# A two-block transformer on one core: an earlier copy, an earlier scaling, and splits moved within their stages

## What was changed

Four things are moved. ScalarE copies the second sums of a chunk's first tile before the second cast for the next tile, not after the third. In plain tiles VectorE scales the up bank by the norm root while ScalarE computes silu, and multiplies once after it, where it multiplied twice. In layer 1's first feed-forward stage six of the eight rows of the previous layer's final norm are done in plain tiles 1 to 3, not before the additions of the down product; and the first part of the split of chunk 1's first weights goes ahead of that tile's block sums. At the ends of stages VectorE splits the rows before it adds their squares, and both before the split of a down panel; on ScalarE the next stage's first weights are cast before row 5 and after row 7.

```diff
 # ScalarE, seven_tiles
                     if j > first:
                         first_copy_of(l, f, j)
+                    else:
+                        second_copy_of(l, f, j)
                     if more:
                         block_first(l, f, j + 1, 1)
                     if j > first:
                         seven_silu(l, f, j - 1)
                     if more:
                         block_first(l, f, j + 1, 2)
-                    second_copy_of(l, f, j)
+                    if j > first:
+                        second_copy_of(l, f, j)
 # ScalarE, end of ffn
                 for k in range(KD):
-                    if k in (1, 3):
+                    if k in (1, 3, 5):
                         act.wait_ge(down_done, down_at(l, f, c, k) + 1)
-                        split_down(l, f, c, k + 3)
+                        if k < 5:
+                            split_down(l, f, c, k + 3)
+                        else:
+                            after_ffn(l, f, 0)
                     ...
-                    if k in (5, 7):
-                        after_ffn(l, f, (k - 5) // 2)
+                after_ffn(l, f, 1)
 # VectorE, plain_tile
                 dve.tensor_tensor(silu[:, b, :], bank[2 * b][:, :], rstd, ALU.mult).then_inc(gate_scaled, 1)
+                dve.tensor_tensor(hid_full[:, b, :], bank[2 * b + 1][:, :], rstd, ALU.mult).then_inc(pair_free, 1)
+                dve.drain()
                 dve.wait_ge(silu_ready, g + 1)
-                dve.tensor_tensor(hid_full[:, b, :], silu[:, b, :], bank[2 * b + 1][:, :], ALU.mult).then_inc(pair_free, 1)
-                dve.drain()
-                dve.tensor_tensor(hid_full[:, b, :], hid_full[:, b, :], rstd, ALU.mult).then_inc(hid_whole, 1)
+                dve.tensor_tensor(hid_full[:, b, :], silu[:, b, :], hid_full[:, b, :], ALU.mult).then_inc(hid_whole, 1)
+                if 0 < j < PLAIN - 1:
+                    norm_rows(l, f, j)
                 ...
                 hid_second(l, f, j)
                 if j == PLAIN - 1:
+                    norm_rows(l, f, j)
                     split_down(l, f, 0, 4)
+            def norm_rows(l, f, j):
+                if f == 1 and l:
+                    for d in (2 * j - 2, 2 * j - 1):
+                        norm_row(d)
 # VectorE, first_add
-                if f == 1 and l:
+                if f == 1 and l and d >= 2 * PLAIN - 2:
                     last = norm_row(d)
 # VectorE, ffn
-                    if j == 2:
-                        for b in (N1, T3, N2):
-                            operand_second(...)
+                    for b in (N1, T3) if j == 2 else (N2,) if j == 3 else ():
+                        operand_second(...)
                 ...
+                block_second(l, f, PLAIN, 0)
                 block_sums_of(l, f, PLAIN)
                 for d in range(4, KD):
                     ...
-                    for part in range(4):
+                    for part in range(1, 4):
                         block_second(l, f, PLAIN, part)
                 ...
                 for k in range(KD):
                     down_add(l, f, c, k)
                     dve.drain()
-                    if k in (1, 3):
-                        split_down(l, f, c, k + 3)
-                    for m in (k - 1, k) if k == KD - 1 else (k - 1,) if k else ():
+                    rows_ = (k - 1, k) if k == KD - 1 else (k - 1,) if k else ()
+                    for m in rows_:
                         second_part(...)
+                    for m in rows_:
                         add_square(n, m)
                         ...
+                    if k in (1, 3):
+                        split_down(l, f, c, k + 3)
```

More of the change, by code:

```diff
@@ L2725, in ffn @@
                         mix_operands()
-                    if j == 2:
-                        for b in (N1, T3, N2):
-                            operand_second(l, f, b, operand_part(b, True), mixes[:, b - N1], operand_part(b))\
-                                .then_inc(part_split, 1)
+                    for b in (N1, T3) if j == 2 else (N2,) if j == 3 else ():
+                        operand_second(l, f, b, operand_part(b, True), mixes[:, b - N1], operand_part(b))\
+                            .then_inc(part_split, 1)
                 late_second(l, f, B11)
```

## The program it belongs to

```python
def swiglu(h, w_gate, w_up, w_down):
    return (jax.nn.silu(h @ w_gate) * (h @ w_up)) @ w_down

for l in range(2):
    x = x + 0.5 * swiglu(rms_norm(x, ffn1_norm[l]), ffn1_w_gate[l], ffn1_w_up[l], ffn1_w_down[l])
    ...  # mixers, x = x + concat(...) @ w_out[l]
    x = x + 0.5 * swiglu(rms_norm(x, ffn2_norm[l]), ffn2_w_gate[l], ffn2_w_up[l], ffn2_w_down[l])
    x = rms_norm(x, final_norm[l])
```

## The kernel as it stood

| what | value |
|---|---|
| time, median of 3 runs (lowest to highest) | 2412.73 us (2410.57 to 2426.49) |
| the profiled execution's own time | 2415.34 us |
| its span | 2413.5 us |
| TensorE matmul busy (PE) | 2347.3 us, 97% |
| TensorE weight load busy (PEld) | 2007.6 us, 83% |
| VectorE busy (DVE) | 1627.2 us, 67% |
| ScalarE busy (ACT) | 1157.2 us, 48% |
| mean granted TensorE clock | 0.995 |
| chain that ended last | PE 82%, DVE 10%, ACT 4% |

### Profiler output for the unedited kernel

How to read it: one execution, slowest core, us unless ns; L and a number is a source line. 1 busy time by engine, 2 the same in 40 slices (tenths; PEclk the granted TensorE clock), 3 DMA queues, 4 the chain that set the end, 5 groups by cost and what they waited for, 6 DMA issues and landing times.

```text
span 2413.5 us, 41243 instructions
## 1 busy us (share of the span) xinstructions
PE 2347.3 (97%) x17012; PEld 2007.6 (83%) x17012; DVE 1627.2 (67%) x2547; ACT 1157.2 (48%) x1949; POOL 27.6 (1%) x30
## 2 busy tenths in 40 slices
PE   8999999999999999999999999999999999999998
PEld 6899898856789898978998988667898998779687
DVE  7857665568678577689577655686885676583564
ACT  4435344477445354544354445774453445352623
POOL 0000001000000000000000010000000000000000
PEclk9999999999999999999999999999999999999999
DMA  5323443200223334323333432002333233222001
GB/s 156 101 88 96 114 150 98 81 2 19 71 88 101 92 93 115 92 87 92 105 93 101 166 99 64 19 2 73 100 86 109 88 106 128 79 87 71 1 5 69
DMA packets 273577, 204.32 MB, mean 85 GB/s; under 512 B 9648, under 2 KB 260496, under 8 KB 272880
## 3 DMA queue, kind: packets, MB, share of 16 engines
q1 hardware_dynamic: 272560, 193.85, 27.1%
q0 software_dynamic: 832, 7.85, 0.9%
HBM read 199.57 MB, written 2.10 MB: 84 GB/s over the span
## 4 chain that ended last, share of the span: by engine, by line
PE 82%; DVE 10%; ACT 4%; DVEq 2%; issue 1%; DMA 0%; ACTq 0%; SPq 0%
PE bank L1046 18%; PE bank L1138 10%; PE bank L1140 9%; PE bank L1139 9%; PE bank L1115 6%; PE bank L1116 6%; PE bank L1117 6%; PE bank L1314 4%; PE bank L1345 2%; PE bank L1297 2%; PE bank L1358 2%; PE bank L1405 2%; DVE w_lo L2473 1%; ACT w_hi L1837 1%; PE bank L1650 1%
## 5 line engine op out<-in xcount | busy, mean ns | idle before, releaser
L2473 DVE TENSOR_TENSOR w_lo<-raw,w_hi 128x2048 fp32r<-128x2048 f32 (+2 forms) x117 | 240.2, 2053 | 171.0 <-ACT w_hi L1837 170.8
L1837 ACT CAST w_hi<-raw 128x2048 fp32r<-128x2048 f32 (+2 forms) x118 | 201.9, 1711 | 177.8 <-PE bank L1117 82.7
L1115 PE MATMUL bank<-hid_hi,w_hi 128*128 128x512 f32 x704 | 275.6, 391 | 2.3 <-DVE hid_lo L2562 2.2
L1116 PE MATMUL bank<-hid_lo,w_hi 128*128 128x512 f32 x704 | 274.9, 390 | 0.0
L1117 PE MATMUL bank<-hid_hi,w_lo 128*128 128x512 f32 x704 | 274.4, 390 | 0.0
L1138 PE MATMUL bank<-h_hi,w_hi 128*128 128x256 f32 x864 | 246.8, 286 | 3.6 <-DVE w_lo L2649 3.6
L1139 PE MATMUL bank<-h_lo,w_hi 128*128 128x256 f32 x864 | 246.4, 285 | 0.0
L1140 PE MATMUL bank<-h_hi,w_lo 128*128 128x256 f32 x864 | 246.3, 285 | 0.0
L2649 DVE TENSOR_TENSOR w_lo<-raw,w_hi 128x1024 fp32r<-128x1024 f32 x144 | 175.3, 1217 | 3.2 <-ACT w_hi L1909 3.2
L1138 PEld LDWEIGHTS bank<-h_hi,w_hi 128*128 128x128 f32 x864 | 167.9, 194 | 5.4 <-issue 4.6
L1139 PEld LDWEIGHTS bank<-h_lo,w_hi 128*128 128x128 f32 x864 | 168.0, 194 | 0.8
(11 more groups left out here) (497 smaller groups left out, 5511.8 us busy)
## 6 DMA issues: line engine op xcount, KB each, us to landing
raw<-in_ffn_w_up SPq DMA_DIRECT2D x88, 512.0 KB, 5.3
raw<-in_ffn_w_gate SPq DMA_DIRECT2D x87, 512.0 KB, 4.0
raw<-in_ffn_w_down SPq DMA_DIRECT2D x96, 384.0 KB, 3.7
raw<-in_w_in SPq DMA_DIRECT2D x60, 512.0 KB, 4.6
raw<-in_w_out SPq DMA_DIRECT2D x24, 512.0 KB, 4.4
raw<-in_ffn_w_down SPq DMA_DIRECT2D x16, 512.0 KB, 4.7
na_bias<-in_na_rel POOLq DMA_DIRECT2D x2, 1792.0 KB, 7.5
t_bias<-in_t_rel POOLq DMA_DIRECT2D x2, 1792.0 KB, 11.6
```

What stands on the lines that cost most here:

```text
L1115: pe.matmul(to, hi(k), hid_hi[:, k, :], start=(k == 0), stop=False)
L1116: pe.matmul(to, hi(k), hid_lo[:, k, :], start=False, stop=False)
L1837: act.copy(w_hi[:, at, 0:n], raw[:, at, 0:n]).then_inc(hi_ready[at], 1)
L2473: dve.tensor_tensor(w_lo[:, at, 0:n], raw[:, at, 0:n], w_hi[:, at, 0:n].bitcast(F32), ALU.subtract)\
```

## Expected

TensorE, busy 97% of the span, was taken as the bound, so gains come only from its waits. 22 + 3.6 + 1.5 + 1 - 1 = 27 us off 2412.7 gave 2385 us, range 2374 to 2401 with 8 chances in 10.

## Timing with the edit

The kernel now needs 1.6% less time.

| | before | after |
|---|---|---|
| time, median | 2411.94 us | 2374.35 us |
| lowest to highest | 2410.57 to 2426.49 us (4 runs) | 2373.11 to 2383.72 us (4 runs) |
| the profiled execution's own time, and its span | 2415.34, 2413.5 us | 2383.72, 2381.9 us |
| TensorE matmul busy | 2347.3 us | 2345.3 us |
| TensorE idle (span less busy) | 66.2 us | 36.6 us |

The ratio is 0.984, with a 95% interval of 0.9817 to 0.9863: 37.6 us less by the medians. That lies at the very edge of the range (2374 to 2401 us), and the gain is 1.36 times the 27.7 us of the forecast (2412.7 to 2385 us).

What follows compares the result with a forecast made beforehand.

Steps and rivals of the forecast that it cites:

- The copy holds TensorE up, not the low part that the trace names: At 12 chunk starts, TensorE's 23.3 us of waits come from ScalarE's copy of the second sums, not VectorE's more_lo.
- 22 us for the copy: At chunk starts, copying the second sums ahead of the waiting cast removes 22 of 23.3 us of TensorE waits.
- Layer 1's row norms: In layer 1, the row norms leave the way of the first block's split: at most 3.6 us gained.
- Scaling the up bank during silu: In the chain to the hidden split, one multiplication is taken out: about 1.5 of 2.2 us gained.
- Later splits at stage ends: At stage ends, the later splits give perhaps 1 of 2.5 us.
- The norms lengthen the plain tiles of layer 1: In layer 1, the moved norms lengthen VectorE's plain tiles: a cost put at 1 us.
- The way to a slower end: Norms delay plain tiles' weight split and the copy holds back its cast; every chunk waits 2 us later: about 2415 us.

## Afterwards

### Why the prediction was right in its cause and short in its sum

The main cause of the measured gain is the earlier copy. With that one copy moved in the kernel before, and nothing else, the time fell from 2413.35 to 2384.2 us, 29.2 of the 37.6 us (2411.94 to 2374.35 us) that the whole change brought; with all of the change but the copy it was 2407.77 us.

**The copy holds TensorE up, not the low part that the trace names: right.** The prediction read the 12 waits of 23.3 us in the first tiles of chunks, which the trace put down to VectorE's more_lo (the low part of the next tile's summed weights), as waits for ScalarE's copy of the second sums, because that copy ended just before TensorE went on and had stood behind a cast that idled 2.72 us for VectorE's sums. The ends alone could not decide it: the copy ended at 188.84 us and more_lo at 188.89, and TensorE went on at 188.99. The runs did. Moved ahead of that cast, the copy leaves no such wait; put one cast later, it makes 12 waits, 15.8 us in all, that the trace then puts down to the copy itself; put two casts later, 27.2 us. TensorE's wait covers a low part and the copy, and the low part named, which that product does not read, merely ended last.

**22 us for the copy: this is the step that failed, the mis-sized term.** The prediction counted 22 us as gone for the copy; moved alone it gave 29.2 us, and put back alone it took 33.4 us. The waits' length was right (22.8 us went), but they were priced at their length alone, and the sum had no term for what comes behind a wait. The runs showed two such prices. TensorE's restart adds 0.2 us to each wait (41 matmuls around one took 6.92 us with a wait of 1.90 us and 4.80 us without), 2.4 us for the 12. And in the kernel before the granted clock fell to half behind three of the 12, at 1.5 us each (8.43 us for the same matmuls), as well as at layer 1's wait of 3.6 us and at a stage's end. In the changed kernel it did not fall in any feed-forward stage. So the copy was worth 23.3 + 2.4 + 4.5 = 30.2 us by the traces. The clock's share is read from single profiled executions; in the medians it is known only as what the waits and restarts leave, 3.5 us of the 29.2. The executions' mean granted clock points the same way for the whole change: 0.997 in 9 of 20 of the kernel before and less in the rest, 0.999 in three of four of the changed kernel. The Trainium skill, "TensorE: Matmul & The Clock Gate", section "Part 1: The HAM clock gate", says that the array's clock stands at 1.2 or 2.4 GHz by how busy TensorE has lately been; the trace agrees on the two levels, 0.50 and 1.00 of full, with matmuls starting 0.21 and 0.12 us apart.

**Layer 1's row norms, "at most 3.6 us": right as a bound, wrong as a gain of their own.** Done alone, with the earlier first part of the split, they gave 2418.17 against 2413.35 us: the wait of 3.6 us went, but the next wait grew from 1.9 to 4.1 us and three in other stages from 1.9 to 2.5 us, since VectorE idled 0.57 us for a cast that the moved part had covered. Under the earlier copy those later waits are no longer TensorE's, but a wait of 1.5 us comes up one tile later, and 2.1 us of the 3.6 remain as a gain.

**Scaling the up bank during silu, about 1.5 of 2.2 us: right.** The wait for the hidden split is gone, and 0.8 us at the same products is left. **Later splits at stage ends, 1 of 2.5 us: too low.** Both waits are gone, and with them the lower clock that stood behind one of them. The two terms are read from the traces of the kernel before and the changed one; neither was run alone.

**The norms lengthen the plain tiles of layer 1, 1 us: not seen** as a wait of TensorE in the changed kernel, where the largest wait on a plain tile's work is 0.3 us. With the norms moved alone it is seen: layer 1's wait for the hidden split grew from 0.9 to 1.6 us. Which other part of the change covers it was not run. The way to a slower end, the copy holding back the cast behind it, did not come about either: the cast went on waiting for VectorE's sums, 1.97 us after the copy was done.

The terms as measured: 22.8 + 2.1 + 1.4 + 2.5 = 28.8 us of waits, 2.4 us of restarts and 37.6 - 31.2 = 6.4 us left, most of it clock (5.3 us by an estimate from the profiled execution, whose 8.7 us of clock are reduced by the 3.4 us that it lies above the median), in place of a forecast of 27 us. Of the 10.6 us between, 8.8 lie in what the sum had no term for and 1.8 in the sizes of the waits. That the time still lies at the edge of the range is owed to the range's width and not to the sum.

What stays open is why the clock fell behind some of the waits of 1.9 us and not behind others of the same length: in the kernel before it fell at 189 us and not at 285 us. With the copy alone put back it fell behind five of 12 waits, of 1.9 to 4.2 us, in place of three. And about 1 us of the 37.6 us has no account.

### What to carry to other kernels

On an engine that works in order, put a short operation that the critical engine waits for ahead of a long one that is itself still waiting, wherever its inputs are ready: here 0.36 us of copying went into 2.72 us of idle time. Where the trace puts a wait for several semaphores down to an engine that was merely busy till then, look for what else the wait covers and what of it ended just before the wait did, and move that alone to test it. Price a wait of TensorE by the same matmuls with and without it, which takes in the restart and the clock lost behind it, and not by its length alone; and expect a wait that is shortened alone to reappear at the next semaphore while a later bottleneck still stands.

### What was not expected of the hardware

Waits of 1.9 us in a TensorE that was otherwise busy throughout were followed, some of them, by a stretch at half the granted clock that cost about 1.5 us. Counted over the profiled executions of the kernel before, the changed kernel and the four trials, the clock fell behind 5 of 25 waits of 1.9 us in front of the seven-product tiles, behind none of three of 2.3 to 2.4 us, and behind all 11 of 2.46 to 4.2 us. Behind 12 waits of 0.95 to 1.54 us there it stayed at 1.00, but it fell behind two of six waits of 1.25 to 1.27 us at stage ends. Four more short falls had no wait of 0.9 us or more in the 5 us before them. So the length of a wait alone does not tell.

One execution of the changed kernel spent 34 us of its second block at 0.50 of the clock and took 2383.72 us, where three others took 2373.11 to 2374.71 us. Such executions are not of the change's making: 6 of the 20 timed executions of the kernel before had a mean granted clock of 0.987 to 0.989 and took 2422.16 to 2428.13 us, against a median of 2413.35. No trace shows one of those six, so where they lost it stays open.
